# Two transformer blocks in one launch on one core: unread products in waits, the third norm's total moved in the order, and attention residuals placed ahead of late weight pieces

**Profiler page.** How to read it: one execution, slowest core, us unless ns; L and a number is a source line. 1 busy time by engine, 2 the same in 40 slices (tenths; PEclk the granted TensorE clock), 3 DMA queues, 4 the chain that set the end, 5 groups by cost and what they waited for, 6 DMA issues and landing times.

```text
span 1668.7 us, 31472 instructions
## 1 busy us (share of the span) xinstructions
PE 1608.7 (96%) x12788; PEld 1558.9 (93%) x12788; DVE 1114.4 (67%) x2399; ACT 929.9 (56%) x2022; POOL 179.7 (11%) x164
## 2 busy tenths in 40 slices
PE   7999999999999999989989999999999989999998
PEld 7999999999999999989979999888898879999997
DVE  6555588786656877565368775676467876678862
ACT  5444365564435654366456543556676876466652
POOL 5000000000000000001130000102333532100000
PEclk9999999999999999999989999999999989999999
DMA  8554555555555545544255655743353335545551
GB/s 270 170 170 158 185 171 167 168 173 168 164 179 177 176 158 165 189 151 128 65 165 182 189 173 177 211 126 102 104 179 123 102 102 177 178 152 181 184 173 45
DMA packets 260256, 266.02 MB, mean 159 GB/s; under 512 B 4787, under 2 KB 259073, under 8 KB 260112
## 3 DMA queue, kind: packets, MB, share of 16 engines
q1 hardware_dynamic: 258576, 260.72, 49.4%
q0 software_dynamic: 1536, 3.29, 0.8%
HBM read 262.90 MB, written 1.09 MB: 158 GB/s over the span
## 4 chain that ended last, share of the span: by engine, by line
PE 85%; DVE 7%; ACT 6%; issue 1%; DMA 0%; SPq 0%; DVEq 0%; ACTq 0%
PE ps L952 53%; PE ps L954 26%; DVE wl L2099 2%; ACT wh L1425 1%; ACT SP L1227 1%; DVE CY L2187 1%; PE ps L716 1%; ACT EX L1367 0%; ACT EX L1364 0%; ACT EX L1363 0%; PE ps L736 0%; DMA X<-in_x 0%; PE ps L752 0%; DVE swMX L1885 0%; PE ps L783 0%
## 5 line engine op out<-in xcount | busy, mean ns | idle before, releaser
L2099 DVE TENSOR_TENSOR wl<-raw,wh 128x512 fp32r<-128x512 f32 (+1 forms) x960 | 637.2, 712 | 325.0 <-ACT wh L1425 319.1
L1425 ACT ACTIVATE wh<-raw 128x512 fp32r<-128x512 f32 (+1 forms) x1004 | 553.0, 611 | 200.9 <-PE ps L952 199.9
L952 PE MATMUL ps<-XH,wh 128*128 128x258 f32 (+3 forms) x2528 | 641.0, 290 | 8.5 <-ACT XH L1052 4.7
L954 PE MATMUL ps<-XH,wl 128*128 128x258 f32 (+3 forms) x2528 | 636.0, 287 | 0.0
L952 PEld LDWEIGHTS ps<-XH,wh 128*128 128x128 f32 x2528 | 483.8, 191 | 14.9 <-issue 10.8
L954 PEld LDWEIGHTS ps<-XH,wl 128*128 128x128 f32 x2528 | 483.0, 191 | 0.2
L952 PE MATMUL ps<-XL,wh 128*128 128x258 f32 (+3 forms) x2528 | 340.6, 286 | 0.0
L952 PEld LDWEIGHTS ps<-XL,wh 128*128 128x128 f32 x2528 | 322.8, 189 | 1.5 <-issue 1.4
L954 PE MATMUL ps<-HH,wl 128*128 128x272 f32 (+1 forms) x704 | 172.9, 283 | 0.0
L952 PE MATMUL ps<-HH,wh 128*128 128x272 f32 (+1 forms) x704 | 172.9, 284 | 0.0
L954 PEld LDWEIGHTS ps<-HH,wl 128*128 128x128 f32 x704 | 132.4, 188 | 0.0
(11 more groups left out here) (434 smaller groups left out, 2004.1 us busy)
## 6 DMA issues: line engine op xcount, KB each, us to landing
raw<-in_ffn_wg SPq DMA_DIRECT2D x44, 1024.0 KB, 5.3
raw<-in_ffn_wu SPq DMA_DIRECT2D x44, 1024.0 KB, 5.3
raw<-in_w_in SPq DMA_DIRECT2D x33, 1024.0 KB, 5.3
raw<-in_ffn_wd SPq DMA_DIRECT2D x32, 1024.0 KB, 5.2
raw<-in_w_ffn_in SPq DMA_DIRECT2D x22, 1024.0 KB, 5.1
raw<-in_ffn_wd SPq DMA_DIRECT2D x16, 768.0 KB, 4.5
raw<-in_conv_w_in SPq DMA_DIRECT2D x12, 1024.0 KB, 5.2
raw<-in_kv_w SPq DMA_DIRECT2D x8, 1024.0 KB, 5.5
```

Of the source, the lines that this page charges most:

```text
L952: mm = e.matmul(o, hi[:, k, c], xk, start=begin, stop=stop)
L954: e.matmul(o, lo[:, k, c], xk, start=False, stop=False)
L1425: e.activation(wh[u.n % NH][:, c], raw[u.n % NR][:, c], ACT.Copy).then_inc(s_hi, 1)
L2099: e.tensor_tensor(wl[u.n % NR][:, c], raw[u.n % NR][:, c], wh[u.n % NH][:, c].bitcast(F32), ALU.subtract).then_inc(s_lo, 1)
```

**Old kernel.**

- time, median of 3 runs: 1665.94 us (1665.62 to 1667.89)
- the profiled execution, own time: 1670.58 us
- its span: 1668.7 us
- TensorE matmul busy: 1608.7 us (96%)
- TensorE weight load busy: 1558.9 us (93%)
- VectorE busy: 1114.4 us (67%)
- ScalarE busy: 929.9 us (56%)
- GpSimd busy: 179.7 us (11%)
- mean granted TensorE clock: 0.987 of full speed

**Reference program.**

```python
def swiglu(x, wg, wu, wd):
    return (jax.nn.silu(x @ wg) * (x @ wu)) @ wd
...
    h = jnp.concatenate([jnp.broadcast_to(meta.astype(x.dtype)[None], (bsz, N_META, D_MODEL)), x], axis=1)
    k_sh = v_sh = c_sh = None
    for l in range(DEPTH):
        h = layer_norm(DEEPNORM_ALPHA * h + 0.5 * swiglu(h, ffn1_wg[l], ffn1_wu[l], ffn1_wd[l]),
                       ln_gain[l, 0], ln_bias[l, 0])
        if l < N_A:
            mix = short_conv(h, conv_w_in[l], conv_w[l], conv_w_out[l])
        else:
            j = l - N_A
            mix = forgetting_attention(h, attn_w_q[j], attn_w_o[j], k_sh, v_sh, c_sh)
        h = layer_norm(DEEPNORM_ALPHA * h + mix, ln_gain[l, 1], ln_bias[l, 1])
        h = layer_norm(DEEPNORM_ALPHA * h + 0.5 * swiglu(h, ffn2_wg[l], ffn2_wu[l], ffn2_wd[l]),
                       ln_gain[l, 2], ln_bias[l, 2])
        if l == N_A - 1:
            k_sh, v_sh, c_sh = shared_kv(h, kv_w, f_bias)
    return h[:, N_META:]
...
    for i in range(DEPTH_2):
        h = h + valid_h * mixer_block(h, valid_f32, norm_mix_w[i], w_in[i], ...)
        h = h + valid_h * conv_ffn(h, norm_ffn_w[i], w_ffn_in[i], ...)
    y = rmsnorm(h, norm_final_w)
    return y[:, BLOCK:]
```

**Change tried.** Products of 128 x 256 that nobody reads (`pe_warm`) are put on TensorE: 22 at the start, ahead of the wait for x, 8 ahead of norm 4's mean and 10 behind it, 5 and 14 in norm 5. The first VectorE instruction now fills the tile that the 22 read. The total of norm 3's squares stands 15 steps later in the lists of TensorE, ScalarE and VectorE (GpSimd's list and the plan's queue grow by 15 likewise), and clearing `VM` and `PT0` goes from VectorE to GpSimd, with a semaphore of its own for `ZR`. The split of the last two `ob` groups' pieces ahead (pieces 2 and 3 of one unit, all four of the next) is put behind the step in which norm 4 begins, and GpSimd no longer takes pieces 1 and 3 of the first units of the last first-block FFN: VectorE takes them. x's two tiles are loaded ahead of the identity and the meta rows, and ScalarE's copy of the identity comes later.

```diff
@@ -350,7 +350,7 @@
     s_cbz, s_lg, s_sp, s_cum = sem("cbz"), sem("lg"), sem("sp"), sem("cum")
     s_nc, s_nch, s_ncl, s_gt, s_ctt = (sem(n) for n in ("nc", "nch", "ncl", "gt", "ctt"))
     s_mt, s_st, s_smk = sem("mt"), sem("st"), sem("smk")
-    s_kq, s_vmz, s_vt, s_vm = sem("kq"), sem("vmz"), sem("vt"), sem("vm")
+    s_kq, s_vmz, s_zr, s_vt, s_vm = sem("kq"), sem("vmz"), sem("zr"), sem("vt"), sem("vm")
     s_sc2, s_sc1, s_s2, s_s1 = (sem(n) for n in ("sc2", "sc1", "s2", "s1"))
     s_mx, s_nm, s_ex, s_es, s_sm, s_rc, s_pn = (sem(n) for n in ("mx", "nm", "ex", "es", "sm", "rc", "pn"))
     s_t6, s_p6, s_t7, s_p7, s_av = (sem(n) for n in ("t6", "p6", "t7", "p7", "av"))
@@ -411,7 +411,6 @@
     def plan_ffn(f, wg, wu, wd):
         P.ring = (0, 2, 4)
         for j in range(11):
-            P.pool = (1, 3) if f == 3 and j < 2 else ()
             P.group(("gate", f, j), wg, KD, 256 * j, 2, two(s_fr, 44 * (f - 1) + 4 * j) if f else two(s_sg, 2 * j))
             P.group(("up", f, j), wu, KD, 256 * j, 2, two(s_fr, 44 * (f - 1) + 4 * j + 2) if f else two(s_hp, 2 * j))
             if f and j == 0:
@@ -450,7 +449,7 @@
     plan_ffn(1, A["ffn2_wg"][0], A["ffn2_wu"][0], A["ffn2_wd"][0])
     plan_norm(2, 9 + 28)
     plan_ffn(2, A["ffn1_wg"][1], A["ffn1_wu"][1], A["ffn1_wd"][1])
-    P.queue(35)
+    P.queue(50)
     attn_free = P.bank[4], P.bank[5]
 
     def plan_kv(j):
@@ -566,6 +565,11 @@
         return ps.rearrange("p (a c) -> p a c", a=n)
 
 
+    def pe_warm(e, n, x, bank):
+
+        for _ in range(n):
+            e.matmul(PS[bank][:, 0:256], x[:, 0:128], x[:, 0:256], start=True, stop=True)
+
     def pe_mean(e, i, n0):
         mean = PS[7][:, n0:T]
         if i == 0:
@@ -579,7 +583,12 @@
 
     def pe_norm(e, i, n0, more=0):
 
+        if i == 4:
+            e.wait_ge(s_s2, 8)
+            pe_warm(e, 8, KXH[:, 0, :], 4)
         pe_mean(e, i, n0)
+        if i == 4:
+            pe_warm(e, 10, KXH[:, 0, :], 4)
         yield
         yield from idle(4 + 3)
         e.wait_ge(s_qa, 4 * i + 4)
@@ -589,15 +598,17 @@
 
     def pe_norm5(e):
         pe_mean(e, 5, NMETA)
+        pe_warm(e, 5, XHW[:, 0, :], 0)
         for k in range(KD):
             e.wait_ge(s_sq, 25 + (1, 2, 3, 3, 4, 4, 5, 5)[k])
             e.matmul(PS[6][:, NMETA:T], mean1[:], R[:, k, NMETA:T], start=k == 0, stop=k == 7).then_inc(s_var, 1)
+        pe_warm(e, 14, XHW[:, 0, :], 0)
         yield
 
     def pe_ln(e, i, n0, res):
         pe_mean(e, i, n0)
         yield
-        yield from idle(8)
+        yield from idle(8 + 15)
         e.wait_ge(s_qa, 4 * i + 4)
         e.matmul(PS[6][:, n0:T], mean1[:], R[:, 0, n0:T], start=True, stop=True).then_inc(s_var, 1)
         yield
@@ -929,7 +940,7 @@
                     if until:
                         e.wait_ge(*until)
                 if G.joint:
-                    e.wait_ge(s_vmz, 1)
+                    e.wait_ge(s_zr, 1)
                     e.matmul(PS[G.b0][:], ZR[:], XHW[0:8, 0:2, :].rearrange("p a c -> p (a c)")[:, 0:512],
                              start=True, stop=False)
             for part in range(2):
@@ -973,6 +984,8 @@
                     side.run(at["rs", (0, 1, 2, 4)[f]])
             side.run(at["ffn", f])
             gemms([("down", f, j) for j in range(4)], x_hid[f])
+        e.wait_ge(s_const, 1)
+        pe_warm(e, 22, XHW[:, 7, :], 0)
         e.wait_ge(s_x, 64)
         for c in range(KD):
             b, f = 4 + c % 4, slice(c * 128, (c + 1) * 128)
@@ -1118,7 +1131,7 @@
                 e.activation(R[:, s, n0:T], XC[:, s, n0:T], ACT.Square).then_inc(s_sq, 1)
             yield
             yield
-        yield
+        yield from idle(1 + 15)
         e.wait_ge(s_var, var_done[i])
         act_rstd(e, PS[6][:, n0:T], 3, T - n0, i)
         yield
@@ -1424,12 +1437,12 @@
                 e.wait_ge(s_acc if which == "acc" else s_unit, count)
         e.activation(wh[u.n % NH][:, c], raw[u.n % NR][:, c], ACT.Copy).then_inc(s_hi, 1)
 
-    def splits(e, side, G, piece):
+    def splits(e, side, G, piece, upto=4):
 
         for u in G.units:
             ahead = units[u.n + LA] if u.n + LA < len(units) else None
             for point in range(2 * u.g):
-                if point in u.split_at and ahead and u.split_at[point] < ahead.npiece:
+                if point in u.split_at and ahead and u.split_at[point] < min(upto, ahead.npiece):
                     piece(e, ahead, u.split_at[point])
                 if point:
                     side.run(u.steps[point - 1])
@@ -1502,13 +1515,13 @@
 
         e.preload_act_table_set("silu_and_others")
         e.wait_ge(s_x, 64)
-        e.activation(identR[:], ident[:], ACT.Copy).then_inc(s_idr, 1)
         for c in range(KD):
             e.wait_ge(s_xt, c + 1)
             e.activation(XH[:, c, :], PS[4 + c % 4][:, 0:T], ACT.Copy).then_inc(s_xh, 1)
         for n in range(LA):
             for q in range(units[n].npiece):
                 high(e, units[n], q)
+        e.activation(identR[:], ident[:], ACT.Copy).then_inc(s_idr, 1)
         ffn(0, 0)
         side.run(at["ln", 0])
         for j in range(4):
@@ -1788,8 +1801,7 @@
             if j == 3:
                 dve_square_sum(e, R, n0, s_sq, 5 * i, 4 * i)
             yield
-        yield
-        yield
+        yield from idle(2 + 15)
         for k in range(KD):
             if k == 0:
                 e.wait_ge(s_rs, i + 1)
@@ -2102,8 +2114,8 @@
     def vector(e):
         side = Side(dve_steps(e))
 
-        def group(name):
-            splits(e, side, groups[name], low)
+        def group(name, upto=4):
+            splits(e, side, groups[name], low, upto)
             return groups[name]
 
         def rooted(dst, G, m, p, s):
@@ -2154,7 +2166,7 @@
 
         def residual(names, i, n0, h_done):
             for j, name in enumerate(names):
-                G = group(name)
+                G = group(name, (4, 4, 2, 0)[j] if i == 4 else 4)
                 for m in range(2):
                     k = 2 * j + m
                     if k == 0:
@@ -2212,6 +2224,7 @@
                                        in1=XH[:, k, n0:T].bitcast(F32), op0=ALU.mult,
                                        op1=ALU.subtract).then_inc(s_xl, 1)
 
+        e.memset(XHW[:, 7, :].bitcast(F32), 1.0).then_inc(s_const, 1)
         e.memset(mean1[:], 1.0 / 1024)
         e.memset(mean5[:], 1.0 / 512)
         e.memset(cc[:, 0:1], 1e-5)
@@ -2286,12 +2299,9 @@
         ffn(1, 0, [(s_h, 16)])
         side.run(at["ln", 2])
         ffn(2, NMETA, [(s_h, 24), (s_hm, 1), (s_b, 64)])
-        for b in VM:
-            e.memset(b[:], 0.0)
         for b in fa.MX + fa.SM:
             e.memset(b[:], 0.0)
-        e.tensor_copy(ZR[:], cm[0:8, 0:128])
-        e.memset(fa.PT0[:], 0.0).then_inc(s_vmz, 1)
+        e.tensor_copy(ZR[:], cm[0:8, 0:128]).then_inc(s_zr, 1)
         for name in (("k", 0), ("v1", 0)):
             side.run(group(name).after)
         side.run(at["kv0"])
@@ -2307,6 +2317,10 @@
         side.run(at["ob"])
         residual([("ob", j) for j in range(4)], 4, NMETA, [(s_h, 32)])
         side.run(at["ln", 4])
+        for j, q0 in ((2, 2), (3, 0)):
+            ahead = units[groups["ob", j].units[0].n + LA]
+            for q in range(q0, ahead.npiece):
+                low(e, ahead, q)
         ffn(3, NMETA, [(s_h, 40)])
         side.run(at["ln5"])
         G1, G2 = group("kv2"), groups["dt"]
@@ -2420,7 +2434,7 @@
         e.wait_ge(s_smk, 1)
         e.dma_start(scratch, SMK).then_inc(s_b, 16)
         yield
-        yield from idle(35)
+        yield from idle(50)
         for h in range(11):
             yield from idle((h < 8) + (0 <= h - 3 < 8))
             if 0 <= h - 1 < 8:
@@ -2537,6 +2551,10 @@
         e.dma_start(HOT, A["c_hot"]).then_inc(s_b, 16)
         e.dma_start(SMK, A["c_smask"]).then_inc(s_b, 16)
         ffn(2)
+        e.wait_ge(s_res, 32)
+        for b in VM:
+            e.memset(b[:], 0.0)
+        e.memset(fa.PT0[:], 0.0).then_inc(s_vmz, 1)
         for j in range(4):
             group(("k", j))
             group(("v1", j))
@@ -2607,10 +2625,10 @@
 
 
     def sync(e):
+        e.dma_start(X1[:], A["x"][0, 0:128, :]).then_inc(s_x, 16)
+        e.dma_start(X2[:], A["x"][0, 128:256, :]).then_inc(s_x, 16)
         e.dma_start(ident[:], A["c_ident"]).then_inc(s_x, 16)
         e.dma_start(X0[:], A["meta"]).then_inc(s_x, 16)
-        e.dma_start(X1[:], A["x"][0, 0:128, :]).then_inc(s_x, 16)
-        e.dma_start(X2[:], A["x"][0, 128:256, :]).then_inc(s_x, 16)
         for u in units:
             if u.n >= NR:
                 which, count = units[u.n - NR].done
```

**Predicted.** The prediction took TensorE (96% busy) to bound the kernel. Start 4, third norm 5, norm after attention 6 and mixer norm 1 sum to 16 us off 1665.9, giving 1650 us, 8 in 10 between 1643 and 1658.

**Outcome.** New time over old: 0.9955, so close to no change.

The changed kernel took 1660.96 us (median of 8 runs, 1655.94 to 1661.76), the kernel before 1667.01 us beside it (8 runs, 1665.62 to 1671.37). The ratio, which compares the means of the runs, is 0.9955, 95% interval 0.9941 to 0.9968: some 7.5 us faster (the medians differ by 6.1 us), where 16 were forecast, and outside the stated range. The profiled execution took 1660.89 us and its span is 1659.1 us, against 1668.7 us before, so the two traces differ by 9.6 us; the profiled execution of before (1670.58 us) lies 3.6 us above its median, which is why the traces differ by more than the medians.

What follows compares the result with a forecast made beforehand.

Steps and rivals of the forecast that it cites:

- Third norm: At norm 3, TensorE's 6.6 us wait for its total shrinks to some 2 us, part returned before q; 5 us gained.
- Norm after attention: At norm 4, residual about 3 us sooner without GpSimd splits, fillers give back some 3 us of half clock; 6 us.
- the late pieces on VectorE: Around norm 4, pieces split late on VectorE cost little, being wanted a gemm later; no separate size given.
- The forecast's own way to the other side: Late norm 3 total starves q, VectorE's extra pieces delay last FFN: about 8 us each, 1674 us; slower 0.03.
- The unread products: At the start, 22 raise the pace before the transposes; at norm 4, fillers give back some 3 us of half clock.
- At norm 5: At the mixer norm, 2.2 us wait for UH and half clock behind; VectorE's chain still sets the pace, so 1 us.
- The start: At kernel start, 22 unread products during x loads bring transposes, splits and first gemm about 4 us sooner.

**Why the prediction was too high: VectorE's chain to norm 4's total, and a start that mostly stayed at half clock.**

The kernel became faster by 7.5 us (ratio 0.9955, interval 0.9941 to 0.9968; 9.6 us between the two traces), where 16 us were forecast. The main cause of the gain is norm 3, the norm beside the key and value gemms: 5.1 of the 9.6 us, 3.7 of them because the total of its squares stands later in TensorE's order. The main cause of the shortfall is norm 4, the norm behind the attention: VectorE's work up to its total sets when TensorE can go on, and 1.2 us came there of 6.

**Third norm: forecast 5 us, 5.1 us in the traces.** The forecast was that a total placed later in TensorE's order waits less and that part of the gain is returned in front of q. The wait fell from 6.6 to 1.2 us and the half clock behind it went; TensorE was 8.8 us ahead at that point and gave 3.6 back up to the second key gemm: 1.9 at the total's new place and 1.7 in q's first gemm and at the first products of the attention, 0.65 of them a wait for ScalarE. With the total put back alone, the stretch of the trace with norm 3 grew by 3.7 us and the wait rose to 5.2 us. The remaining 1.5 us are put down to the clearing of the tiles VM on GpSimd, the other part of the change there; no run undid that alone. In the whole time that kernel did not differ from the changed one (ratio 0.9951, 0.9933 to 0.9969): its five executions lie between 1657.13 and 1665.7 us, and in the profiled one, the fastest, the clock happened to stay up at the start, which made that 3.4 us shorter. So the share of norm 3 is shown by the traces, not by the medians.

**Norm after attention: forecast 6 us, 1.2 us came.** The forecast added the waits and the half clock that TensorE showed in front of and behind the norm: 3 us for the earlier residual and 3 us for unread products that hold the clock. The FFN did start earlier: 3.4 us behind the attention's last product, where it was 8.2 before. The step that failed is that these 6 us reach the end. Two gemms later TensorE needs the norm's total, and that comes from VectorE, whose chain from the first residual to the last sum shortened only from 29.4 to 26.3 us. Before, TensorE's half clock ran beside that chain and cost nearly nothing: TensorE came to the total's product 0.9 us after VectorE's last sum. Now TensorE arrives at full clock and waits 2.85 us, which leaves 3.5 us of gain at the third gemm; in the profiled execution the clock also falls in that wait, to 0.50 from 868 to 875 us, which takes 2.4 us more. In two other profiles with the same work there (with the total of the third norm put back, and with 34 unread products at the start) the clock held behind the same wait, and the gain was 3.8 us, so the clock decides between 1.2 and 3.8 us, and neither is 6. Six of the eight runs have the profiled execution's time within 1 us. The forecast had also called the late pieces on VectorE cheap because they are wanted a gemm later; they are cheap for the gemm, but they stand ahead of the sums, as 6 of the 12 pieces that take 7.31 us there. Taking the splits off GpSimd gave nothing on balance, by the rows of the two traces: VectorE's four groups that had run beside them took 4.8 us longer before than the same groups now (2.38, 2.18, 3.46 and 1.24 us, against 1.29, 0.96, 1.29 and 0.95), and the eight pieces that VectorE has taken over cost some 4.9 us, at 0.61 us each. The 3.1 us by which the chain shortened are idle time of VectorE, 4.8 us before and 1.7 now. The forecast's own way to the other side, that VectorE with GpSimd's pieces holds back the last FFN, is what happened, at less than the 8 us put on it.

That this chain sets the pace is shown by taking work from it: with VectorE's remainders and sums in norm 4 formed on 32 of 256 columns, the wait went, the stretch from the attention to the third FFN gemm from 18.68 to 15.30 us, and the kernel took 1653.2 us (ratio 0.9905, 0.9889 to 0.9921). That the order inside the chain hardly matters is shown by putting the late pieces back ahead of the residuals: the FFN started 4.1 us later, and the third gemm only 0.6 us later (19.31 us). Giving GpSimd four of the 12 pieces again did not help either: 2.4 us of pieces were saved, and 3.5 us lost on two groups of additions that ran beside it.

**The unread products: forecast to give back some 3 us at norm 4 and to help at the start and at norm 5.** Without any of them the kernel was as fast (ratio 0.9955, 0.9938 to 0.9971), so the 3 us counted for them at norm 4 are not there: the FFN's first gemm ran at full clock without them as well (3.9 us up to its XL products in both traces), and the wait for the norm's total, with half clock behind it, was there in both. At norm 4 they held TensorE back when the mean was wanted, and the stretch was 0.9 us shorter without them. At norm 5 the forecast gave 1 us; the wait for UH fell from 2.2 to 0.5 us, and the stretch behind it did not shrink (215.15 us before, 215.38 after, 215.37 without them). VectorE was busy without a gap from 1067 to 1075 us, behind that norm, in the trace before, which fits with the forecast's own remark that its chain sets the pace, but no run here took work from that one.

**The start: forecast 4 us, 2.0 us came.** About 0.7 us of that stays without the unread products (first gemm's XL products at 21.66 us against 22.31); the other order of the loads is the likely cause, which no run tested alone. The forecast took it that 22 products bring the pace up and that it then holds. They took 4.34 us, the first 14 at half pace; TensorE then stood 1.2 us until the last of the loads, that of the meta rows, landed, two groups of transposes ran at full pace, and from 7.9 us on the clock was 0.50 until 18.1 us. In one profile of the same products the clock held, with 18 products in the row of 16 us instead of 11, and the same point came at 16.87 us instead of 20.28, 5.4 us sooner than before. So the forecast's size does occur, but in one of the five profiles that have these 22 products (16.87 to 22.05 us), and what decides it stays open. The Trainium skill, TensorE: Matmul & The Clock Gate, section "What's actually happening", says that the number of slow products at a start varies from run to run of the same kernel; these five profiles, alike up to that point, agree: 12, 13, 14, 16 and 19 of the 22 products ran at half pace.

**The range.** 1643 to 1658 us took every term as reached. The term of the start hung on a clock that the trace before could not show to hold, and the term at norm 4 on a chain that was followed only to the next product. The eight runs of the changed kernel include one of 1655.94 us and one of 1658.28 us; the other six lie between 1660.78 and 1661.76.

**What to carry to other kernels.**

A wait or a half clock of the busiest engine is worth something only if the next thing that it needs from another engine is then ready; follow that engine's chain to the next point where they meet, and count its work, before adding up waits. Here, counted from the attention's last product, TensorE was 4.8 us earlier at the FFN and 3.5 us earlier two gemms on, because VectorE's 26 us to the norm's total had become the limit. Work that is put off to keep one result early still has to be counted ahead of the next result of the same engine. And unread products belong only where nothing wanted queues behind them: VectorE's wait for norm 4's mean was 1.50 us behind 8 of them and 0.89 us without.

**What the runs showed of the hardware.**

- The same wait of TensorE at the same product (2.81 to 2.88 us) was followed by half clock in two profiles (the changed kernel and the one without unread products) and by none in two others (norm 3's total back, and 34 products at the start). What decides it was not settled; from the start of the gemm behind it to that gemm's XL products it took 6.35 and 5.53 us in the first two and 4.0 us in the others.
- A stretch at half clock can cost next to nothing: in the kernel before, the first FFN gemm behind the attention ran at 0.50 (11 products in the row of 868 us, where 19 fit in that of 872 us), and the total behind it was ready only 0.9 us before TensorE wanted it.
- Three VectorE additions with both inputs in SBUF took 4.05 us beside GpSimd's split and 2.29 us alone. GpSimd's two pieces then took 9.02 us, against 2.73 us for the two before, while VectorE's 8 pieces ahead of those additions, beside GpSimd too, kept their 0.61 us each.
